# Regrouping the sliding-window attention units of a decoder kernel: one head of a pair with four blocks, instead of both heads with two blocks

**Profiler page.** The page is one execution under the profiler, slowest core; times in us unless marked ns, Lnnn a source line. Parts: engine busy times, 40 slices in busy tenths (PEclk is TensorE's granted clock), DMA queues, the critical chain, the costliest instruction groups (busy, mean ns, idle before and its releaser), DMA issues.

```text
span 3295.2 us, 50429 instructions
## 1 busy us (share of the span) xinstructions
PE 3106.0 (94%) x19117; PEld 2986.7 (91%) x19117; DVE 1509.0 (46%) x1729; ACT 851.3 (26%) x1708; POOL 1551.0 (47%) x1153
## 2 busy tenths in 40 slices
PE   6999999999899999999968999999999999899996
PEld 6999999999889999999948898899899889799985
DVE  6999999999831114000091324333443343500053
ACT  5111111211221224121231223222222232422232
POOL 2778778787733334333344233233233323144475
PEclk9999999999999999999989999999999999899998
DMA  5121221211122225222273211111111211433386
GB/s 162 41 71 50 57 59 47 71 54 52 55 98 94 86 94 171 65 72 65 85 277 94 57 51 45 51 48 45 55 42 51 55 42 48 142 97 94 96 298 223
DMA packets 171677, 284.87 MB, mean 86 GB/s; under 512 B 62008, under 2 KB 72504, under 8 KB 171576
## 3 DMA queue, kind: packets, MB, share of 16 engines
q1 hardware_dynamic: 127328, 222.48, 22.5%
q10 hardware_dynamic: 41912, 52.32, 4.4%
q0 software_dynamic: 2352, 8.88, 0.7%
HBM read 218.44 MB, written 67.15 MB: 87 GB/s over the span
## 4 chain that ended last, share of the span: by engine, by line
PE 48%; issue 15%; POOL 15%; DVE 13%; ACT 4%; DMA 3%; SPq 0%; POOLq 0%; ACTq 0%; DVEq 0%
PE z_even L512 8%; PE z_even L513 8%; PE z_even L515 8%; PE z_odd L512 7%; PE z_odd L513 7%; PE z_odd L515 7%; POOL w_lo L1014 6%; POOL work L1095 3%; POOL work L1087 3%; DMA work<-conv_scratch 2%; ACT work L932 1%; DVE work L1407 1%; DVE work L1410 1%; POOL work L1123 1%; DVE aux L1311 1%
## 5 line engine op out<-in xcount | busy, mean ns | idle before, releaser
L1014 POOL TENSOR_TENSOR w_lo<-w_raw,w_hi 128x512 fp32r<-128x512 f32 x528 | 746.3, 1423 | 1367.8 <-ACT w_hi L731 1367.5
L512 PE MATMUL z_even<-u_hi,w_hi 128*128 128x364 f32 (+1 forms) x2784 | 924.3, 332 | 79.5 <-POOL u_lo L1175 33.8
L512 PE MATMUL z_odd<-u_hi,w_hi 128*128 128x364 f32 (+1 forms) x2784 | 941.7, 338 | 54.2 <-POOL w_lo L1014 54.2
L513 PE MATMUL z_odd<-u_lo,w_hi 128*128 128x364 f32 (+1 forms) x2784 | 925.3, 332 | 0.0
L513 PE MATMUL z_even<-u_lo,w_hi 128*128 128x364 f32 (+1 forms) x2784 | 920.5, 331 | 0.0
L731 ACT ACTIVATE w_hi<-w_raw 128x512 fp32r<-128x512 f32 x528 | 331.7, 630 | 1702.5 <-PE z_even L515 820.0
L515 PE MATMUL z_odd<-u_hi,w_lo 128*128 128x364 f32 (+1 forms) x2784 | 638.8, 331 | 0.0
L515 PE MATMUL z_even<-u_hi,w_lo 128*128 128x364 f32 (+1 forms) x2784 | 633.9, 329 | 0.0
L512 PEld LDWEIGHTS z_even<-u_hi,w_hi 128*128 128x128 f32 x2784 | 529.3, 190 | 98.2 <-issue 27.9
L512 PEld LDWEIGHTS z_odd<-u_hi,w_hi 128*128 128x128 f32 x2784 | 533.5, 192 | 91.7 <-POOL w_lo L1014 49.7
L513 PEld LDWEIGHTS z_odd<-u_lo,w_hi 128*128 128x128 f32 x2784 | 534.5, 192 | 0.1
(11 more groups left out here) (148 smaller groups left out, 2242.4 us busy)
## 6 DMA issues: line engine op xcount, KB each, us to landing
w_raw<-in_w SPq DMA_DIRECT2D x528, 256.0 KB, 2.7
work<-in_x SPq DMA_DIRECT2D x32, 544.0 KB, 5.6
work<-branch_scratch SPq DMA_DIRECT2D x31, 544.0 KB, 5.2
conv_scratch<-work ACTq DMA_DIRECT2D x16, 544.0 KB, 2.7
work<-conv_scratch SPq DMA_DIRECT2D x16, 544.0 KB, 3.7
resid_scratch<-work ACTq DMA_DIRECT2D x16, 544.0 KB, 6.7
branch_scratch<-work ACTq DMA_DIRECT2D x16, 512.0 KB, 2.6
branch_scratch<-work POOLq DMA_DIRECT2D x15, 544.0 KB, 3.0
```

The costliest lines, as they stand in the source:

```text
L512: pe.matmul(o, w_hi[:, q, at:at + P], chunk(u_hi[:, k, :], c), start=(i == 0), stop=False)
L513: pe.matmul(o, w_hi[:, q, at:at + P], chunk(u_lo[:, k, :], c), start=False, stop=False)
L1014: pool.tensor_tensor(w_lo[:, q, :], w_raw[:, q, :], w_hi[:, q, :].bitcast(F32), ALU.subtract).then_inc(w_lo_ready, 1)
```

**Timings so far.**

| | us |
|---|---|
| median of 3 runs | 3299.47 |
| lowest, highest | 3296.78, 3304.09 |
| the profiled execution | 3296.78 |
| its span, first to last instruction | 3295.2 |
| TensorE matmul busy | 3106.0 (94%) |
| VectorE / ScalarE / GpSimd busy | 1509.0 / 851.3 / 1551.0 |
| layer-1 pair steps | about 1857 to 2847 |

**Computes.**

```python
def swa_prompt(q, k, v, sinks):
    ...
    kb, vb = band(k), band(v)          # each block of 128 keys together with the block before it
    s = jnp.einsum('bnqkgd,bnjkd->bnkgqj', qb, kb, ...) * (HEAD_DIM ** -0.5)
    mask = ((diff >= 0) & (diff < WINDOW) & (kpos >= 0))[None, :, None, None]
    p = sink_softmax(s, mask, sinks...)
    o = jnp.einsum('bnkgqj,bnjkd->bnqkgd', p.astype(v.dtype), vb)

def sink_softmax(s, mask, sink):
    m = jnp.maximum(jnp.max(s, axis=-1, keepdims=True), sink)
    p = jnp.exp(s - m)
    return p / (jnp.sum(p, axis=-1, keepdims=True) + jnp.exp(sink - m))
```

**Patch.** A unit u now holds four consecutive blocks of one head: head p = u % 2, blocks 4 (u // 2) to 4 (u // 2) + 3. The four items keep their places i in `s_qk`, `sc`, `pc`, `pp`, the number of matmuls of a pair step stays, and so does the order of units, of engines' steps and of the semaphores. ScalarE's copy and the preset of block 0's missing half follow the new places: block 0 is now item 0 of unit 0 and of unit 1. The sink is now one number per partition for a whole unit, so two of the three tiny steps of `row_max` take it as a scalar operand.

```diff
             def scores(g, jj, u):
 
+                p, hh = u % 2, u // 2
                 pe.wait_ge(s_free, 17 * g + 4 * jj + u + 1)
-                for r in range(2):
-                    b = 2 * u + r
+                for i in range(4):
+                    b = 4 * hh + i
                     lo = BLK if b == 0 else 0
-                    for p in range(2):
-                        mm = pe.matmul(s_qk[:, 2 * p + r, lo:2 * BLK], qf[HD * p:HD * p + HD, BLK * b:BLK * b + BLK],
-                                       kd[HD * p:HD * p + HD, BLK * (b - 1) + lo:BLK * b + BLK], start=True, stop=True)
+                    mm = pe.matmul(s_qk[:, i, lo:2 * BLK], qf[HD * p:HD * p + HD, BLK * b:BLK * b + BLK],
+                                   kd[HD * p:HD * p + HD, BLK * (b - 1) + lo:BLK * b + BLK], start=True, stop=True)
                 mm.then_inc(s_done, 1)
...
             def values(g, jj, u):
+                p, hh = u % 2, u // 2
                 pe.wait_ge(pt_read, 17 * g + 4 * jj + u + 2)
-                for r in range(2):
-                    b = 2 * u + r
-                    o = [z_even[HD * p:HD * p + HD, 1 + b // 4, BLK * (b % 4):BLK * (b % 4) + BLK] for p in range(2)]
-                    for p in range(2):
-                        mm = pe.matmul(o[p], vd[:, b, :], pc[:, 2 * p + r, :], start=True, stop=(b == 0))
-                    for p in range(2):
-                        if b > 0:
-                            mm = pe.matmul(o[p], vd[:, b - 1, :], pp[:, 2 * p + r, :], start=False, stop=True)
+                for i in range(4):
+                    b = 4 * hh + i
+                    o = z_even[HD * p:HD * p + HD, 1 + hh, BLK * i:BLK * i + BLK]
+                    mm = pe.matmul(o, vd[:, b, :], pc[:, i, :], start=True, stop=(b == 0))
+                    if b > 0:
+                        mm = pe.matmul(o, vd[:, b - 1, :], pp[:, i, :], start=False, stop=True)
                 mm.then_inc(pv_done, 1)
...
-                have = bass.ds(1, 2, step=2) if u == 0 else slice(0, 4)
-                act.activation(sc[u][:, have, :], s_qk[:, have, 0:BLK], ACT.Copy).then_inc(s_copied, 1)
+                first = 1 if u // 2 == 0 else 0
+                act.activation(sc[u][:, first:4, :], s_qk[:, first:4, 0:BLK], ACT.Copy).then_inc(s_copied, 1)
...
-                if u == 0:
-                    link(dve.memset(sc[u].rearrange("p (h r) k -> p h r k", h=2)[:, :, 0, :], NEG))
+                sink = cols[:, bass.ds(C_SINK + 8 * g + 2 * jj + u % 2, 1)]
+                if u // 2 == 0:
+                    link(dve.memset(sc[u][:, 0, :], NEG))
...
                 link(dve.tensor_reduce(st[:, 0:4], sc[u], AX.X, ALU.max))
-                link(dve.scalar_tensor_tensor(out=two(0), in0=two(0), scalar=HD ** -0.5, in1=sinks,
-                                              op0=ALU.mult, op1=ALU.max))
+                link(dve.tensor_scalar(st[:, 0:4], st[:, 0:4], HD ** -0.5, sink, ALU.mult, ALU.max))
                 link(dve.tensor_scalar(st[:, 4:8], st[:, 0:4], -1.0, None, ALU.mult))
-                dve.tensor_tensor(two(8), two(4), sinks, ALU.add).then_inc(max_ready, 1)
+                dve.tensor_scalar(st[:, 8:12], st[:, 4:8], sink, None, ALU.add).then_inc(max_ready, 1)
```

More of the change, by code:

```diff
@@ L1400, in row_max @@
                 st = stats[:, 28 * u:28 * u + 28]
-                sinks = cols[:, bass.ds(C_SINK + 8 * g + 2 * jj, 2)].unsqueeze(2).to_broadcast([P, 2, 2])
-                two = lambda a: st[:, a:a + 4].rearrange("p (h r) -> p h r", h=2)
-                if u == 0:
-                    link(dve.memset(sc[u].rearrange("p (h r) k -> p h r k", h=2)[:, :, 0, :], NEG))
+                sink = cols[:, bass.ds(C_SINK + 8 * g + 2 * jj + u % 2, 1)]
+                if u // 2 == 0:
+                    link(dve.memset(sc[u][:, 0, :], NEG))
                 dve.wait_ge(s_copied, idx + 1)
@@ L1490, in heads @@
                                     ).then_inc(o_read, 1)
-            LINKS_J = 4 * (3 + 2 + 1) + 1
+            LINKS_J = 4 * (3 + 2 + 1) + 2
             LINKS_G = 4 * LINKS_J + 4 + 2 + 1
```

**Effect.** Change in run time: +2.5%.

The changed kernel is slower: 3380.6 us median (4 runs, 3376.7 to 3385.6) against 3299.0 us for the kernel before, ratio 1.0249, 95% interval 1.0235 to 1.0263. A second comparison on another chip, with 5 runs, gave 3384.5 against 3298.7, ratio 1.0262 (1.0248 to 1.0276). The forecast was 3384, 3.4 us above the first of these.

What follows compares the result with a forecast made beforehand. It took TensorE, with a little waiting, to bound the kernel. Profiled 3296.8 + 103.8 of extra TensorE work - 18.0 of waits = 3382.6, plus 1 because the profiled run was the lowest: 3384 us, range 3372 to 3402.

Steps and rivals of the forecast that it cites:

- TensorE's extra work, + 103.8 us: Scores and values in layer 1's 16 pair steps: half-array passes no longer overlap, 6.49 us more per step.
- The waits, - 18.0 us: TensorE's transposes (L618) waiting 27 times for VectorE's read_turned: all these waits go, 18.0 us saved.
- The slack at turn 2: At the transposes of unit 2, the softmax chain through unit 3's scores would be ready 0.7 us before TensorE.
- VectorE's tiny steps: no change: Two changed sink steps in row_max: no time change taken; best case 0.8 us less, worst 0.8 to 1.0 more.
- neighbours in the list use different halves: Before, neighbouring score or value matmuls in TensorE's list ran in pairs; now each pass pays alone, 6.49 us per step.
- Rival 1: Softmax chain still binds at the transposes of unit 2: up to + 15 or + 18 us, 3384 to 3402; 10%.
- Rival 2: On TensorE, a lone half-array pass takes half a whole-array one's time, so only waits go: 3279 us; 3%.
- Rival 3: TensorE's clock falls in the half-empty blocks of each pair step, 5 us lost each, + 80: 3464 us; 4%.
- Rival 4: TensorE's weight loads for score and value passes become exposed, 8.4 us a step, + 134: 3517 us; 2%.

Runs made afterwards that it cites:

- Experiment 8: Changed kernel with VectorE's maximum of unit 3 done three times instead of once: 3384.1 us; done five times: 3402.4 us.
- experiment 6: Changed kernel with the two sink steps of row_max put back to the old two-source operations: 3382.1 us, ratio 1.0255.
- Experiments 1: Kernel before, only the order of a unit's score matmuls changed, both blocks of the first head, then of the second: 3298.6 us against 3299.3.
- 3: Kernel before, score and value matmuls of each unit both ordered by head, units unchanged: 3324.7 us, ratio 1.0078.
- 4: Kernel before, value matmuls ordered block by block, heads alternating every four passes: 3299.6 us, ratio 0.9999.
- experiment 9: Kernel before, scores of units 1, 2 and 3 moved earlier and ScalarE's copy of unit 1 put ahead of unit 0's exponentials: 3280.6 us, ratio 0.9943.
- experiment 2: Kernel before, only the order of a unit's value matmuls changed, all of the first head, then all of the second: 3325.7 us, ratio 1.0083.

**Why the prediction came out as it did.**

- **TensorE's extra work, + 103.8 us.** Held in each block: units 0 and 1 take 1.71 us (1.71 predicted), units 2 and 3 1.92 (1.93), values 0 and 1 1.67 (1.67), values 2 and 3 1.89 (1.89). The plain step came to 65.32 us (65.4), the sample step to 80.50 (80.6).
- **The waits, - 18.0 us.** Held. The list of waits of the changed kernel has no wait of L618 for VectorE any more, where the earlier trace rows had 27. The 18.0 us is rough: the prediction's own figures by kind make 12 x 1.42 + 4 x 0.50 = 19.0, a difference that the runs' spread hides. The slack at turn 2 is 0.55 us, not the 0.7 of the sum: counted from unit 3's scores, the copy came 0.05 us later than assumed, VectorE's part took 5.48 us instead of 5.43 (its last sink step takes 0.23), and TensorE was there 0.03 sooner. Experiment 8 shows that this slack was real, and experiment 6 that the sink steps, which lie on this chain, cost nothing while it lasts.
- **"VectorE's tiny steps: no change."** For the time it held. As a statement on their durations it missed: the two sink steps take 234 and 229 ns on average instead of 208 and 163, together some 0.1 us more per unit. The wait for GpSimd stayed, on the same middle step (0.97 us before; now 0.96 in unit 3 and 0.90 in unit 1). Neither of the two new forms was held up like it: the longest of the 64 runs of L1409 is 0.30 us, of L1411 0.23, so no run shows a new form blocked for a whole GpSimd operation.
- **The reason given for the loss, "neighbours in the list use different halves", was too narrow.** As a rule about the list it is wrong. The sum came out all the same because this change does not test the difference, which the prediction never considered; to that extent the hit was luck. Experiments 1, 3 and 4 show that neighbours are not needed: the other half's work may stand up to four passes behind. The changed kernel's units hold work for one half only, so that reach does not help it, and the sum was unaffected. Had the change kept the unit's contents and only reordered them, the same reasoning would have predicted 3320, 3338 and 3363 us for what measured 3299, 3326 and 3325.
- **Rivals.** Rival 1 (the chain binds again) did not occur; experiment 8 shows what it takes, more than 0.55 us on the chain. Rival 2 (a lone half-array pass is twice as fast): a lone pass of 256 columns takes 0.216 us (eight in 1.92, of which 0.2 is start and drain), as much as a pair did. Rival 3 (the clock): 1.00, the upper of its two levels, in the plain step, and 0.94 in the step with samples (0.93 before), so the half-empty blocks did not lower it here. Rival 4 (loads no longer hidden): the blocks are as long as their passes alone, a pass starts every 0.216 us and its load of 0.19 us on the same 64 rows lies inside that, so loads stayed hidden; the rule that this rival went by is not borne out here.

**What to carry to other kernels.**

When two matmuls that each need half of the array use different halves, they cost the time of one (a pair of 256-column passes 0.215 us, one alone 0.216). Whether they do is read from how many are under way in a narrow window and from the union by shape, never from the mean duration. A regrouping that gathers work by head, for simpler operands elsewhere, gives that up, and here the simpler operands did not even shorten VectorE's steps. Waits of the bounding engine are worth looking for first: moving three units' scores and one copy of ScalarE earlier gave 0.57% (experiment 9), against the 2.5% that this change cost.

**What the runs showed of the hardware.**

- Matmuls on different halves can start out of the list's order. In experiment 1 the second head's short passes started before the first head's long ones, and in experiment 2 the second head started with four of the first head's eight passes left. The Trainium skill, "TensorE: Matmul & The Clock Gate", section "Part 3: Packing small matmuls — row/col tiling", says that matmuls keep program order in start and end and only weight loads are pulled ahead; these starts say otherwise for matmuls on different halves; on their ends, which the records only model, the runs say nothing. The reach of four passes rests on three shapes: four passes ahead (experiment 1, row halves; overlap at once), six or eight ahead (experiment 2, column halves; after two or four alone), and four in turns (experiment 4). Why it is four, and whether passes or matmuls count (four passes are two float32 matmuls here), was not tried.
- A one-source VectorE step on 128 x 4 numbers takes 0.17 us with a constant and 0.23 with a per-partition operand, and 0.96 when GpSimd has just begun a 1.04 us operation on SBUF. Such a wait can swallow a delay ahead of it: 1.45 us more of maximum cost the chain only 0.65 (experiment 8).
